# Channel sums for a LayerNorm: matmuls with ones over tiles that GpSimd has added in pairs

**Profile.** The page is one execution under the profiler, slowest core; times in us unless marked ns, Lnnn a source line. Parts: engine busy times, 40 slices in busy tenths (PEclk is TensorE's granted clock), DMA queues, the critical chain, the costliest instruction groups (busy, mean ns, idle before and its releaser), DMA issues.

```text
span 4396.7 us, 74832 instructions; the slowest of 8 cores (4375.6 to 4396.7 us)
## 1 busy us (share of the span) xinstructions
PE 4130.3 (94%) x24416; PEld 2321.2 (53%) x24416; DVE 2291.7 (52%) x3618; ACT 1362.7 (31%) x2430; POOL 792.2 (18%) x945
## 2 busy tenths in 40 slices
PE   6799999998998989999999999999998999999997
PEld 3345455554544546465645455555555464656564
DVE  3466564875252442626266565757733526262625
ACT  1223232232242422334333232222323334242423
POOL 3131212112013040302021212102020302011112
PEclk9899999999999999999999999999999999999999
DMA  9757565445859577474749455444447563737462
GB/s 252 183 157 145 150 149 144 153 156 125 223 131 193 163 151 197 128 221 134 202 132 181 117 136 139 130 142 145 146 144 195 150 195 110 214 121 205 132 202 93
DMA packets 388142, 701.81 MB, mean 160 GB/s; under 512 B 203138, under 2 KB 225026, under 8 KB 357044
## 3 DMA queue, kind: packets, MB, share of 16 engines
q1 hardware_dynamic: 288276, 538.73, 39.7%
q0 software_dynamic: 99488, 158.30, 19.1%
HBM read 652.78 MB, written 171.64 MB: 188 GB/s over the span
## 4 chain that ended last, share of the span: by engine, by line
PE 76%; DMA 13%; issue 3%; SPq 3%; DVE 3%; ACT 1%; POOL 1%; DVEq 0%; POOLq 0%; ACTq 0%
PE ps L355 75%; DMA xb<-xs_a 3%; SPq L380 3%; DMA U<-wc_s 3%; DVE U L364 1%; DMA wout_bf<-w_b 1%; PE ps L435 1%; DMA xb<-xin 1%; DMA zd<-concat 1%; DMA wu_s<-U 1%; DMA rbuf<-xs_a 1%; ACT U L359 1%; POOL rbuf L364 1%; DMA xs_b<-rbuf 1%; DMA rbuf<-w_out 1%
## 5 line engine op out<-in xcount | busy, mean ns | idle before, releaser
L355 PE MATMUL ps<-xT,wbuf 128*128 128x384 bf16 (+5 forms) x14208 | 2529.6, 340 | 44.2 <-ACT U L361 44.1
L355 PEld LDWEIGHTS ps<-xT,wbuf 128*128 128x128 bf16 x14208 | 1380.8, 98 | 1144.8 <-issue 64.6
L361 ACT ACTIVATE U<-ps 128x384 bf16<-128x384 f32 (+8 forms) x1200 | 604.8, 511 | 1325.6 <-PE ps L355 1187.6
L355 PE MATMUL ps<-wout_bf,concat 128*128 128x512 bf16 (+1 forms) x4192 | 922.1, 381 | 17.3 <-DVE concat L364 11.9
L355 PEld LDWEIGHTS ps<-wout_bf,concat 128*128 128x128 bf16 (+1 forms) x4192 | 409.6, 98 | 510.1 <-issue 30.6
L364 DVE TENSOR_TENSOR U<-ps,U 128x448 bf16<-128x448 f32 (+3 forms) x480 | 283.8, 591 | 343.1 <-PE ps L355 291.9
L361 ACT ACTIVATE rbuf<-rbuf,mvt 128x1024 f32<-128x1024 f32 (+1 forms) x131 | 150.8, 1151 | 834.8 <-DVE rbuf L367 706.9
L355 PE MATMUL ps<-U 128*128 128x224 bf16 (+3 forms) x3040 | 315.9, 266 | 82.6 <-DMA U<-wc_s 61.0
L367 DVE SCALAR_TENSOR_TENSOR U<-ps,colp,Bias 128x224 f32<-128x224 f32 (+1 forms) x320 | 139.0, 434 | 447.6 <-PE ps L355 420.5
L364 POOL TENSOR_TENSOR rbuf<-rbuf,lnb 128x1024 f32<-128x1024 f32 (+1 forms) x131 | 307.9, 2351 | 263.4 <-ACT rbuf L361 244.2
L367 DVE SCALAR_TENSOR_TENSOR concat<-U,ps 128x384 bf16<-128x384 bf16 (+1 forms) x168 | 95.4, 569 | 496.3 <-PE ps L355 458.0
(11 more groups left out here) (59 smaller groups left out, 1919.6 us busy)
## 6 DMA issues: line engine op xcount, KB each, us to landing
wbuf<-wu_s SPq DMA_DIRECT2D x232, 1024.0 KB, 6.0
U<-wc_s SPq DMA_DIRECT2D x320, 288.0 KB, 6.1
xs_a<-rbuf POOLq DMA_DIRECT2D x65, 512.0 KB, 3.0
wu_s<-w_o POOLq DMA_DIRECT2D x96, 256.0 KB, 9.6
rbuf<-xs_a SPq DMA_DIRECT2D x40, 512.0 KB, 7.0
wc_s<-U SPq DMA_DIRECT2D x64, 288.0 KB, 3.2
rbuf<-xin SPq DMA_DIRECT2D x33, 512.0 KB, 3.5
xb<-xs_a POOLq DMA_DIRECT2D x65, 256.0 KB, 15.5
```

Of the source, the lines that this page charges most:

```text
L355: P.op("pe", lambda e: e.matmul(o, lhsT=lhsT, rhs=rhs, start=start, stop=stop), reads=r, writes=w)
L361: P.op("act", lambda e: e.activation(out=o, in_=i, func=func, scale=scale), reads=r, writes=w)
```

**Starting point.**

- time before: median 4558.76 us of 2 runs (4394.73 and 4722.78)
- the profiled execution's own time: 4398.19 us
- its span, slowest core (core 1): 4396.7 us; all cores 4375.6 to 4396.7
- mean granted TensorE clock: 0.973 to 0.977 on all cores
- TensorE busy (PE): 4130.3 us, 94%
- VectorE busy (DVE): 2291.7 us, 52%
- ScalarE busy (ACT): 1362.7 us, 31%
- GpSimd busy (POOL): 792.2 us, 18%
- chain that ended last, by engine: PE 76%, DMA 13%, issue 3%, SPq 3%, DVE 3%, ACT 1%, POOL 1%

**Task.**

```python
def layer_norm(x, g, b):
    mu = jnp.mean(xf, axis=-1, keepdims=True)
    var = jnp.mean(jnp.square(xf - mu), axis=-1, keepdims=True)
    return (xf - mu) * lax.rsqrt(var + LN_EPS) * g + b

def sgu_conformer_layer(x, w_in, w_out, ...):
    u, v, gc, a, bglu, gd = split_cols(x @ w_in, [D_C, D_C, D_C, D_D, D_D, D_D])
    ...
    yc = u * sv.reshape(bsz, s, D_C) * jax.nn.silu(gc)
    # mixer D: GLU -> causal depthwise conv(31) -> LayerNorm -> swish
    z = a * jax.nn.sigmoid(bglu)
    z = causal_depthwise_conv(z, dconv_w, dconv_b)
    z = jax.nn.silu(layer_norm(z, dnorm_g, dnorm_b))
    yd = z * jax.nn.silu(gd)
    return jnp.concatenate([yc, yd], axis=-1) @ w_out
```

**Change tried.** A new function `pair(q)` has GpSimd do two bf16 additions of whole tiles: the squares `sqb[q] + sqb[q+1]`, written over `sqb[q]`, and the values `concat[8+q] + concat[9+q]`, written over `sqb[q+1]`. It is called for q = 0, 2 and 4, behind the squares of those tiles. `stat()` then sums 5 tiles in place of 8 for each of its four results: three pair sums and tiles 6 and 7 as they are. That is 20 matmuls in place of 32.

```diff
+            def pair(q):
+                x0, x1 = sqb[q], sqb[q + 1]
+                tt(x0.ap[:, 0:Wo], x0.ap[:, 0:Wo], x1.ap[:, 0:Wo], ALU.add, x0.k() + x1.k(), x0.k(), eng="pool")
+                tt(x1.ap[:, 0:Wo], concat[:, 8 + q, 0:Wo], concat[:, 9 + q, 0:Wo], ALU.add, [("cc", 8 + q), ("cc", 9 + q)], x1.k(), eng="pool")
+
             def stat():
                 H = Wo // 2
                 mb = []
                 for h in range(2):
                     b1, b2 = nbank(), nbank()
-                    for q in range(8):
-                        mm(bank(b1)[:, 0:H], onesB, concat[:, 8 + q, h * H:(h + 1) * H], q == 0, q == 7, ["onesF", ("cc", 8 + q)], [("ps", b1)])
-                    for q in range(8):
-                        mm(bank(b2)[:, 0:H], onesB, sqb[q].ap[:, h * H:(h + 1) * H], q == 0, q == 7, ["onesF"] + sqb[q].k(), [("ps", b2)])
+                    sl = slice(h * H, (h + 1) * H)
+                    for n_, q in enumerate((1, 3, 5, 6, 7)):
+                        if q < 6:
+                            mm(bank(b1)[:, 0:H], onesB, sqb[q].ap[:, sl], n_ == 0, n_ == 4, ["onesF"] + sqb[q].k(), [("ps", b1)])
+                        else:
+                            mm(bank(b1)[:, 0:H], onesB, concat[:, 8 + q, sl], n_ == 0, n_ == 4, ["onesF", ("cc", 8 + q)], [("ps", b1)])
+                    for n_, q in enumerate((0, 2, 4, 6, 7)):
+                        mm(bank(b2)[:, 0:H], onesB, sqb[q].ap[:, sl], n_ == 0, n_ == 4, ["onesF"] + sqb[q].k(), [("ps", b2)])
                     mb.append((b1, b2))
                 return mb
...
             sqr(0)
             sqr(1)
+            pair(0)
             preload()
             c_unit(1)
             utick(4)
...
             sqr(2)
             sqr(3)
+            pair(2)
             c_unit(2)
             utick(4)
             sqr(4)
             sqr(5)
+            pair(4)
             c_unit(3)
```

**After the run.** The edit cost 0.77% of the run time.

The changed kernel is slower: over runs on one chip it took 1.0077 times as long as the kernel before, 95% interval 1.0063 to 1.0090 (medians 4431.63 and 4398.11 us). Forecast were 4380 us, some 15 us less than before, and a range of 4366 to 4402 us; the measured time lies above it.

What follows compares the result with a forecast made beforehand. TensorE was taken to bound the kernel around the sums: ten shorter sums save 21 us, less 4 in two first stretches leaves 17, taken as 15; 4394.7 - 15 = about 4380 us, 8 times in 10 between 4366 and 4402.

Steps and rivals of the forecast that it cites:

- That TensorE bounds the kernel there, and that the sum of eight tiles takes 6.05 us: Around the sums TensorE never waits; 32 matmuls take 6.05 us per 896-position stretch, and dropping 12 saves 2.27 us.
- That GpSimd has room, and that an addition takes about 2.1 us: On GpSimd, busy 18% of the time, 60 additions of about 2.1 us per 896 elements add 120 us in all.
- That the last pair is the tight one for the sum, with 3 us of slack, and comes 2 us late in the first stretch of each odd layer: At the sum's third matmul: 3 us of slack, but weight DMAs make TensorE wait about 2 us in two first stretches.
- That what is added is only work on GpSimd, and that 15 of the 17 us saved reach the end: Whole kernel: added work lies on GpSimd, savings on TensorE's list; of 17 us saved, 15 us shorten the end time.
- The rival that was written down: GpSimd additions take 4.2 us, last pairs come 1 or 6 us late, VectorE slows: about 4430 us; no separate chance given.

**Why the prediction was wrong.**

**The main cause.** The change was forecast to save 15 us and cost about 34. It has GpSimd add tiles in pairs, so that TensorE sums 5 tiles in place of 8. Its first pair of additions waits on GpSimd for the square of tile 1, and four casting DMAs that load the next stretch's input stand behind it on the same in-order list. In the fourth stretch of layer 1 they went out at 1949.05 us instead of 1874.05, 3.6 us ahead of the eight loads of the conv's last weights; those then landed in 9.2 us instead of 5.1, and TensorE waited 9.26 us instead of 2.7. With the loads put ahead of the pair, and all else of the change kept, the kernel took 4384.8 us against 4398.0 us before (here and below, where no ratio stands beside it: medians over the dies whose four cores all had a mean granted clock of 0.963 or more); with the kernel before and only its loads held behind square 1, the time rose to 1.0081 times (interval 1.0061 to 1.0101), as much as by the change (1.0077). That is shown from both sides.

**That TensorE bounds the kernel there, and that the sum of eight tiles takes 6.05 us: right.** With five tiles to a sum the same place took 3.8 us. The ten sums together gave 15.3 to 17.0 us by core (cores 0 to 3); 17 us were forecast. The forecast counted six stretches of 896 positions and four of 768, but there are five of each, as layer 3 has no halo in its first stretch: 21.1 us in place of 21.4, too little to matter.

**That GpSimd has room, and that an addition takes about 2.1 us: right in kind, a little high.** In bf16 an addition of 896 elements took 1.88 us and one of 768 took 1.64 us, 105.5 us for the 60 (forecast 120). By the Trainium skill, GPSIMD Engine Reference, section "2.1 Instruction dispatch", a two-input body needs some 2.5 cycles an element; an estimate by that page, with the 1.2 GHz of its specifications, is 896 x 2.5 / 1200 = 1.87 us, and the trace agrees.

**That the last pair is the tight one for the sum, with 3 us of slack, and comes 2 us late in the first stretch of each odd layer: right.** In the stretch read it was done 3.1 us before the sum's first weight load, and 3.7 us before the third matmul, which wants it. In the first stretches TensorE waited 1.53 us (layer 1, core 1) and 2.24 us (layer 3, core 3) for GpSimd, and there the sum gained 0.6 us or lost 2.1 us.

**That what is added is only work on GpSimd, and that 15 of the 17 us saved reach the end: the step that failed.** The additions were priced as work (time on an engine that is 18% busy) and checked against the one consumer that waits for them, the sum. Their wait was not followed to what stands behind it on GpSimd's list. The first addition of a stretch takes 1.63 us, and 78.88 us of waiting stand before it; the loads behind it were held for all of that. The diff shows the line, `pair(0)` right ahead of `preload()`, and the page of before lists the loads among GpSimd's issues. The forecast looked at just such an order once, for the weight DMAs ahead of the last pair, but only at what holds up the pair, not at what the pair holds up. What the held loads cost was a term put at nothing; it measured 33 us (4431.5 against 4398.0 us) in the kernel before with nothing changed but that its loads waited for the same square.

**The size.** On core 3 the conv of tiles 6 and 7 grew from 69.5 to 126.2 us over the seven stretches that have a next input to load and are not a layer's first: +57 us, 8 us each. 43 us of it are idle time of TensorE (54.2 for 11.7 us), and 14 us are slower matmuls: after TensorE had sat idle in these waits its granted clock was at the lower of its two levels, 1.2 GHz. The time at that level rose from 216 to 275 us, 57 of the 59 us in these seven places; by an estimate from the 14 us (matmuls at half the rate lose half their time), about half of these 57 us fell in the waits themselves, where a low clock costs nothing. Against the 57 us stand 15 us from the sums and 16 us at the conv of tiles 0 and 1, where the same loads, in their old place, had been in the way: TensorE had waited 12.2 us for the values `U<-zd` there, and does not now. With 4 us more in the other three stretches' conv of tiles 6 and 7 and 5 us less elsewhere, the sum is +24 us on this core. So the loads' old place was not free of cost either: with them issued behind the second pair, after the conv of tiles 6 and 7, both places take the shorter time, and the kernel with the pairs took 4348.8 us.

**The rival that was written down** named the loss, 4430 us, close to the 4431.63 us measured, but by a mechanism that did not occur: additions of 4.2 us, the last pair late in every stretch, and VectorE slowed by 3 us a stretch. The additions took 1.92 us at most, the pair was late in the first stretches alone, and VectorE's busy time on core 3 grew by 18 us in all (2289.6 to 2307.4 us), not by 30. By its own terms (20 us of late pairs and 30 us of VectorE, less the 21 us saved) it would have come to some 4424 us. The number was right by chance.

**What stays open.** Held loads cost 33 us without the pairs and 42 us with them (4398.0 to 4431.5 us, and 4384.8 to 4426.5 us). Over all ten stretches the conv's last two tiles grow by 54 to 68 us a core (median 62) in the changed kernel's second profile, and by 51 to 66 us (median 56) with the loads held alone; that may be a part of the 8 us between them, but the ranges overlap, and it is not shown. Nor did any run show whether some of VectorE's 18 us, which come with the additions, reach the end.

**What to carry to other kernels.**

A new operation on an in-order engine costs what it waits, too, and that cost falls on whatever stands behind it: before placing one, list the DMA issues behind it and ask when they will go out and which transfers they will then meet. Here one addition of a single column, 0.18 us long, cost 33 us in the kernel, and moving one line of loads behind the second pair was worth more (4426.5 to 4348.8 us) than the 15 to 17 us of work that were saved. A load that is early enough can still be in the wrong place: what counted here was whether a transfer that TensorE was about to need was in flight at the time.

**What the runs showed of the hardware beyond that.**

The loads of two queues were under way at the same time: with GpSimd's casting queue at 44.0% of the DMA engines' time and SyncE's at 60.5%, together over 100%, the eight conv weight loads, issued 3.6 us behind four casting loads of 256 KB, landed in 9.2 us instead of 5.1. For its bytes the casting queue took the larger share: 44.0% for 1.05 MB, against 60.5% for 2.51 MB in the same 16 us.

And a wait that is short on the page is dearer than it reads: in the first stretch of layer 3 of the changed kernel, 2.24 us of waiting for GpSimd were followed by matmuls at half the rate (core 3; the granted clock was 0.55 from 3398.4 to 3402.2 us and 1.00 before and behind).

```profile
3398.51 0.46 PE L355 MATMUL ps<-U,onesF 128*128 128x384 bf16 x1 [2.24 <-POOL U L364]
...
3399.41 2.73 PE L355 MATMUL ps<-U,onesF 128*128 128x384 bf16 x8
...
3402.30 0.98 PE L355 MATMUL ps<-U,onesF 128*128 128x384 bf16 x5
```

Eight matmuls took 2.73 us; the five after them, 0.98 us, are at the full rate again. The saving of this sum, 2.0 us, would have paid for the wait of 2.24 us almost in full; with the slow matmuls behind it, the sum lost 2.1 us.

The additions also hold up VectorE. In the first stretch of layer 1 (changed kernel, core 1):

```profile
1236.14 1.87 POOL L364 TENSOR_TENSOR U<-concat 128x896 bf16<-128x896 bf16 x1
1236.42 1.84 DVE L364 TENSOR_TENSOR concat<-U 128x448 bf16<-128x448 bf16 x1 [0.17 <-DVE U L364]
```

The product of two bf16 tiles, 0.39 us long in the kernel before, ended 0.25 us behind the addition. On core 3, 18 of these products took over 0.7 us; each met an addition and ended 0.21 to 0.25 us behind it, and in the kernels without the pairs none took that long.
